# Projections of a hybrid attention layer dealt to eight column tiles, rows sent to heads by small transfers

### What does this kernel compute?

```python
D_MODEL, SEQ, HEAD_DIM, ROPE_DIM = 1024, 2048, 64, 16      # 16 sequences
NSA_HEADS, NSA_GROUPS, DIFF_HEADS, WINDOW, SLC_TOPK = 8, 2, 4, 512, 8

def rope_partial(t, pos):
    r1, r2, rest = t[..., :8], t[..., 8:16], t[..., 16:]
    return concatenate([r1 * cos - r2 * sin, r1 * sin + r2 * cos, rest])

def hybrid_mixer(x, ...):
    (q_nsa, k_c, v_c, k_s, v_s, k_w, v_w, g_nsa, q_df, k_df, v_df, g_merge) = split(x @ w_in)
    k_cmp, v_cmp = compress_blocks(k_c, ...), compress_blocks(v_c, ...)
    o_cmp, probs = compressed_attention(q_nsa, k_cmp, v_cmp)       # queries not rotated
    idx = select_blocks(probs, S)
    o_slc = selected_attention(rope(q_nsa), rope(k_s), v_s, idx)
    o_win = window_attention(rope(q_nsa), rope(k_w), v_w)
    y_a = gates[0] * o_cmp + gates[1] * o_slc + gates[2] * o_win
    y_b = diff_attention(rope(q_df), rope(k_df), v_df, ...)        # softmax 1 - lambda * softmax 2
    gm = sigmoid(g_merge)
    return (gm[0] * (y_a @ w_branch_a) + gm[1] * (y_b @ w_branch_b)) @ w_o

h = layer_norm(ALPHA * x + hybrid_mixer(x)); out = layer_norm(ALPHA * h + swiglu(h))
```

### What does the change do?

- np makes eight column tiles instead of ten (32 groups), na 48 filler groups instead of 56. No rotary column is projected twice. Each tile holds a part of all heads: the two halves of the rotary rows, rows 16 to 31, and rows 32 to 63.
- ScalarE copies each such tile whole from PSUM to a staging tile, VectorE rotates the rotary tiles, and transfers issued by SyncE send runs of 8, 16, 32 rows from there to each head: 64 transfers in np and 64 in na for a sequence, where before there were 24 and 32.
- A head's query tile Tq has rows 0 to 15 rotated, 16 to 63 plain, 64 to 95 the rotary dimensions unrotated (each of the two transfers brings 16 rows, 8 of them wanted), 96 to 127 the selection. The unrotated copy QU is gone. KE and KW hold zeros in rows 64 to 95, the compressed keys hold zeros where the rotated rows are. So compressed and window scores contract over 96 rows (before 128 and 64), selected scores over 128 where the selection acts (before 96) and over 96 in the first block of queries.
- The weights of tiles 4 to 7 are asked for before other loads in the second sequence. SyncE no longer takes part in the barrier at the end of np; TensorE waits for the transfers at the start of na, at its second group of heads, and at the start of da.
- The fillers of na come in another order, and are spread otherwise: 28 in its first half and 20 in its second, where before there were 24 and 32.

```diff
@@ -41,6 +41,14 @@
     return [b + 8 * r + i for r in range(2) for b in bases for i in range(8)]
 
 
+def _eight_heads(base):
+
+    heads = [base + 64 * h for h in range(8)]
+    middle = [b + 16 + i for b in heads for i in range(16)]
+    upper = [b + 32 + i for b in heads for i in range(32)]
+    return _rotary(heads), middle, upper[:128], upper[128:]
+
...
@@ -54,17 +62,20 @@
 def prep_shared(inp):
     w_in = np.asarray(inp["w_in"], np.float32)[0]
     out = {}
-    kcols = [OFF["k_s"], OFF["k_s"] + 64, OFF["k_w"], OFF["k_w"] + 64]
-    cols = _rotary(OFF["q_nsa"] + 64 * h for h in range(8)) + _rotary(kcols + kcols)
-    for name, w in (("k_c", 128), ("v_c", 128), ("q_nsa", 512), ("k_s", 128), ("k_w", 128)):
-        cols += list(range(OFF[name], OFF[name] + w))
+    cols = list(range(OFF["k_c"], OFF["k_c"] + 128)) + list(range(OFF["v_c"], OFF["v_c"] + 128))
+    ks, kw = [OFF["k_s"], OFF["k_s"] + 64], [OFF["k_w"], OFF["k_w"] + 64]
+    cols += [b + 32 + i for b in kw for i in range(32)] + [b + 16 + i for b in ks + kw for i in range(16)]
+    turned, middle, low, high = _eight_heads(OFF["q_nsa"])
+    cols += middle
+    for r in range(2):
+        cols += [b + 8 * r + i for b in ks + kw for i in range(8)] + [ks[r] + 32 + i for i in range(32)]
+    cols += turned + low + high
     out["wn"] = _by_tile(_kmajor(w_in[:, cols]), 128)
     cols = list(range(OFF["v_s"], OFF["v_s"] + 128)) + list(range(OFF["v_w"], OFF["v_w"] + 128))
     cols += list(range(OFF["g_nsa"], OFF["g_nsa"] + 24))
     out["wnv"] = _kmajor(w_in[:, cols])
-    cols = _rotary(OFF["q_df"] + 64 * h for h in range(8)) + _rotary(OFF["k_df"] + 64 * h for h in range(8))
-    for name in ("q_df", "k_df"):
-        cols += list(range(OFF[name], OFF[name] + 512))
+    q, k = _eight_heads(OFF["q_df"]), _eight_heads(OFF["k_df"])
+    cols = [c for part in (0, 1, 2, 3) for which in (q, k) for c in which[part]]
     out["wd"] = _by_tile(_kmajor(w_in[:, cols]), 128)
     out["wdv"] = _kmajor(w_in[:, OFF["v_df"]:OFF["v_df"] + 512])
...
@@ -81,7 +92,8 @@
     w1r = w1.reshape(2, 16, 128, 2, 128).transpose(0, 3, 2, 1, 4)
     out["w1"] = np.ascontiguousarray(w1r.reshape(4, 128, 16, 128))
     w2 = np.asarray(inp["cmp_w2"], np.float32)[0]
-    w2k = np.concatenate([w2[0], w2[0]], axis=1)
+    w2k = np.zeros((256, 96), np.float32)
+    w2k[:, 16:64], w2k[:, 64:72], w2k[:, 88:96] = w2[0][:, 16:64], w2[0][:, 0:8], w2[0][:, 8:16]
     out["w2k"] = _kmajor(w2k)
...
@@ -216,17 +228,16 @@
 
 
 
-TILES = [("c", 0), ("c", 1), ("k", 0), ("k", 1), ("r", 1), ("r", 0)] + [("q", j) for j in range(4)]
-WN_TILE = [2, 3, 8, 9, 1, 0, 4, 5, 6, 7]
+TILES = [("c", 0), ("c", 1), ("p", 0), ("p", 1), ("r", 1), ("r", 0), ("p", 2), ("p", 3)]
 
 
 def units_of(s):
 
     first = [(u, tg) for tg in range(4) for u in range(4)] if s == 0 else [(u, tg) for u in range(4) for tg in range(4)]
-    return [(*TILES[u], tg, u) for u, tg in first + [(u, tg) for u in range(4, 10) for tg in range(4)]]
-
-
-FREED = {"r": ("un_v",), "q": ("un_v",), "c": ("un_v", "un_a"), "k": ("un_v", "un_a")}
+    return [(*TILES[u], tg, u) for u, tg in first + [(u, tg) for u in range(4, 8) for tg in range(4)]]
+
+
+FREED = {"r": ("un_v",), "p": ("un_a",), "c": ("un_v", "un_a")}
 NPT = 6
 
...
@@ -294,19 +305,19 @@
     for n, st in enumerate(out):
         st["key"] = (s, n)
 
-    def pieces(m):
-        if m < 10 or 24 <= m < 32:
+    def pieces(i):
+        if i < 10 or 28 <= i < 36:
             return (4, 4)
-        return (2, 1, 2, 1, 2) if 16 <= m < 24 else (2, 2, 2, 2)
+        if i < 24:
+            return (2, 2, 2, 2) if i < 16 else (2, 1, 2, 1, 2)
+        return (2, 1, 1, 1, 1, 2) if i < 28 else (1,) * 8
 
     n = 0
-    for m in range(56):
-        if m == 24:
+    for i, m in enumerate(FILLS):
+        if i == 28:
             n = next(k for k, st in enumerate(out) if st.get("unit") == units[4])
-        if m == 16:
-            n = 76
         k = 0
-        for piece in pieces(m):
+        for piece in pieces(i):
             out[n]["fill"] = (m, k, k + piece)
             n, k = n + 1, k + piece
...
@@ -319,8 +330,13 @@
 
 
 
-DP_TILES = [(u, tg) for u in (0, 1, 2, 6, 3, 7, 4, 8, 5, 9) for tg in range(4)]
-DP_LOADS = [0, 1, 2, 6, 3, 7, 4, 8, 5, 9]
+DP_TILES = [(u, tg) for u in range(8) for tg in range(4)]
+DP_ORDER = [2, 3, 0, 1, 4, 5, 6, 7]
+
+
+
+FILLS = [*range(8), *(NTT + 4 * u + tg for u in DP_ORDER[:4] for tg in range(4)), *range(8, NTT),
+         *(NTT + 4 * u + tg for u in DP_ORDER[4:] for tg in range(4))]
 
 
...
@@ -438,19 +454,21 @@
     YB = place("yb", "YB", [128, 4, SEQ], BF16)
 
     region("nsa", 66, 142)
-    Tq, QU, KE, KW = [None] * 8, [None] * 4, [None] * 2, [None] * 2
+    Tq, KE, KW, stage = [None] * 8, [None] * 2, [None] * 2, [None] * 4
     for g in range(2):
         for h in range(4 * g, 4 * g + 4):
             Tq[h] = place("nsa", f"Tq{h}", [128, SEQ], BF16)
-        for j in range(2 * g, 2 * g + 2):
-            QU[j] = place("nsa", f"QU{j}", [128, SEQ], BF16)
         KE[g] = place("nsa", f"KE{g}", [128, SEQ], BF16)
-        KW[g] = place("nsa", f"KW{g}", [128, SEQ], BF16)
+        KW[g] = place("nsa", f"KW{g}", [96, SEQ], BF16)
+        if g == 0:
+            for i in range(2):
+                stage[i] = place("nsa", f"stage{i}", [128, SEQ], BF16)
     VSW = place("nsa", "VSW", [128, NTT, 4, 66], BF16)
     GT = place("nsa", "GT", [128, NTT, 24], F32)
-    kcmpL = [place("nsa", f"kcmpL{g}", [128, 128], BF16) for g in range(2)]
-    kcmpH = [place("nsa", f"kcmpH{g}", [128, 128], BF16) for g in range(2)]
+    kcmp = [place("nsa", f"kcmp{g}", [96, 128], BF16) for g in range(2)]
     VC = [place("nsa", f"VC{g}", [128, 98], BF16) for g in range(2)]
+    for i in range(2, 4):
+        stage[i] = place("nsa", f"stage{i}", [128, SEQ], BF16)
 
     region("rope", 175, 191)
...
@@ -459,13 +477,13 @@
     wbuf = [place("wbuf", f"wbuf{i}", [128, 8, 128], BF16) for i in range(4)]
     region("np0", 33.75, 66)
     region("np1", 142, 166)
+    Rr = [place("np0", f"Rr{i}", [128, SEQ], BF16) for i in range(2)]
     w1h = [place("np0", f"w1h{i}", [128, 16, 128], BF16) for i in range(4)]
-    Rr = [place("np0", f"Rr{i}", [128, SEQ], BF16) for i in range(2)]
...
@@ -502,7 +520,7 @@
     region("dwv", 191, 199)
     wdv = place("dwv", "wdv", [128, 8, 512], BF16)
     region("dr0", 170.5, 174.75)
-    region("dr1", 191, 199)
+    region("dr1", 41.75, 49.75)
     dtmpA = place("dr1", "dtmpA", [128, 512], F32)
     dtmpB = place("dr1", "dtmpB", [128, 512], F32)
...
@@ -580,7 +598,7 @@
 
     def end_stage(eng, name, s, k):
         eng.drain().then_inc(*tick("end_" + name, (s, k)))
-        for other in ("pe", "act", "dve", "pool", "sp"):
+        for other in ("pe", "act", "dve", "pool") if k == "np" else ("pe", "act", "dve", "pool", "sp"):
             if other != name:
                 eng.wait_ge(*at("end_" + other, (s, k)))
...
@@ -724,13 +740,19 @@
         g = 0 if eng is act else 1
         rows, p_, t0 = slice(64 * g, 64 * g + 64), pb(np_bank(s, n)), tg * 512
         eng.wait_ge(*at("proj", (s, n)))
-        if kind == "c":
-            each = p_[rows, :].rearrange("p (c q two) -> p q two c", q=8, two=2)
-            to = KC2[j][:, g, :, 32 * tg:32 * tg + 32]
-            copy(out=to[0:64], in_=each[:, :, 0, :])
-            copy(out=to[64:128], in_=each[:, :, 1, :]).then_inc(*tick(who, (s, n)))
-        else:
-            copy(out=(KE, KW)[j][g][0:64, t0:t0 + 512], in_=p_[rows, :]).then_inc(*tick(who, (s, n)))
+        each = p_[rows, :].rearrange("p (c q two) -> p q two c", q=8, two=2)
+        to = KC2[j][:, g, :, 32 * tg:32 * tg + 32]
+        copy(out=to[0:64], in_=each[:, :, 0, :])
+        copy(out=to[64:128], in_=each[:, :, 1, :]).then_inc(*tick(who, (s, n)))
+
+    def np_stage(s, n):
+
+        kind, j, tg, u = units_of(s)[n]
+        if tg == 0 and u >= 6:
+            act.wait_ge(*at(("put_k", "put_m")[j - 2], s))
+        to = stage[j % 2] if kind == "p" else stage[3 - j]
+        act.wait_ge(*at("proj", (s, n)))
+        act.copy(out=to[:, tg * 512:(tg + 1) * 512], in_=pb(np_bank(s, n))).then_inc(*tick("un_a", (s, n)))
 
     def act_np(s):
         if s == 0:
@@ -738,17 +760,14 @@
                 x_cast(s, tt)
         else:
             stored(act, s - 1, 9)
-        for n in range(40):
+        for n in range(32):
             kind, j, tg, u = units_of(s)[n]
             if s == 0 and n < 12:
                 x_cast(s, n + 4)
-            if s and n == 24:
-                act.wait_ge(*at("lnh", (s - 1, "ff", NTT - 1)))
-            if kind == "q":
-                act.wait_ge(*at("proj", (s, n)))
-                act.copy(out=QU[j][:, tg * 512:(tg + 1) * 512], in_=pb(np_bank(s, n))).then_inc(*tick("un_a", (s, n)))
-            elif kind != "r":
+            if kind == "c":
                 np_copies(act, act.copy, "un_a", s, n)
+            else:
+                np_stage(s, n)
         act.wait_ge(*at("vones", (s, 1)))
         for tt in range(NTT):
...
```

(214 more changed lines are left out.)

22 lines of the change are left out of this document (10 added, 12 removed).

### What does the profiler show before the change?

The page is one execution under the profiler, slowest core; times in us unless marked ns, Lnnn a source line. Parts: engine busy times, 40 slices in busy tenths (PEclk is TensorE's granted clock), DMA queues, the critical chain, the costliest instruction groups (busy, mean ns, idle before and its releaser), DMA issues.

```text
span 2501.2 us, 47501 instructions; the slowest of 8 cores (2493.1 to 2501.2 us)
## 1 busy us (share of the span) xinstructions
PE 2365.3 (95%) x15904; PEld 1174.7 (47%) x15904; DVE 1244.6 (50%) x2676; ACT 1145.5 (46%) x1497; POOL 759.7 (30%) x1445
## 2 busy tenths in 40 slices
PE   6988999999999999999989998999999999999997
PEld 3544445555444344444435444555554444444443
DVE  4846553465687212211775665525566961122137
ACT  4268789878223210011424787888861241101112
POOL 2034443343125200010750444433331351001027
PEclk9999999999999999999999999999999999999999
DMA  9410221511525721051983002124124346202402
GB/s 226 75 18 10 35 31 21 94 27 23 125 35 123 135 42 18 9 88 18 254 168 66 8 13 44 27 44 73 25 37 112 66 110 97 43 1 40 74 18 118
DMA packets 155563, 161.98 MB, mean 65 GB/s; under 512 B 100928, under 2 KB 106560, under 8 KB 154816
## 3 DMA queue, kind: packets, MB, share of 16 engines
q0 software_dynamic: 51328, 74.30, 19.9%
q1 hardware_dynamic: 104000, 84.64, 13.2%
HBM read 191.76 MB, written 16.78 MB: 83 GB/s over the span
## 4 chain that ended last, share of the span: by engine, by line
PE 81%; DVE 6%; ACT 5%; issue 4%; DMA 3%; POOL 1%; DVEq 0%; ACTq 0%; POOLq 0%; SPq 0%
PE ps L1750 12%; PE ps L1725 12%; PE ps L1730 12%; PE ps L589 8%; PE ps L959 8%; PE ps L1021 5%; PE ps L1288 4%; PE ps L1303 3%; PE ps L982 3%; PE ps L1631 3%; ACT PT L1052 3%; PE ps L1270 2%; PE ps L1013 2%; PE ps L1497 2%; PE ps L1489 2%
## 5 line engine op out<-in xcount | busy, mean ns | idle before, releaser
L1052 ACT ACTIVATE PT<-ps 128x1024 bf16<-128x1024 f32 (+2 forms) x496 | 442.2, 935 | 66.1 <-PE ps L959 57.2
L1761 ACT ACTIVATE sgt<-ps 128x512 bf16<-128x512 f32 x176 | 105.2, 598 | 650.5 <-PE ps L1725 650.5
L1782 DVE TENSOR_TENSOR AT<-ps,sgt 128x512 bf16<-128x512 f32 x176 | 121.7, 691 | 458.0 <-PE ps L1730 453.9
L1725 PE MATMUL ps<-h1T,wgub 128*128 128x512 bf16 x1408 | 336.6, 382 | 12.3 <-DMA h1T<-hbf 9.1
L1730 PE MATMUL ps<-h1T,wgub 128*128 128x512 bf16 x1408 | 333.6, 380 | 0.0
L1750 PE MATMUL ps<-WDN,AT 128*128 128x512 bf16 x1408 | 304.5, 379 | 0.0
L1333 ACT ACTIVATE DT<-ps 128x1024 bf16<-128x1024 f32 (+1 forms) x288 | 267.1, 977 | 70.2 <-PE ps L1270 70.1
L1078 POOL TENSOR_SCALAR_AFFINE_SELECT PT<-PT 128x128 bf16<-128x128 bf16 x512 | 153.3, 322 | 285.2 <-ACT PT L1052 282.5
L1725 PEld LDWEIGHTS ps<-h1T,wgub 128*128 128x128 bf16 x1408 | 138.1, 98 | 182.0 <-issue 18.9
L1730 PEld LDWEIGHTS ps<-h1T,wgub 128*128 128x128 bf16 x1408 | 138.0, 98 | 167.8 <-issue 3.5
L1750 PEld LDWEIGHTS ps<-WDN,AT 128*128 128x128 bf16 x1408 | 137.8, 98 | 166.1
(11 more groups left out here) (183 smaller groups left out, 3099.5 us busy)
## 6 DMA issues: line engine op xcount, KB each, us to landing
wgub<-wgu POOLq DMA_DIRECT2D x44, 512.0 KB, 6.1
z2acc<-x SPq DMA_DIRECT2D x32, 512.0 KB, 8.4
out<-z2acc SPq DMA_DIRECT2D x32, 512.0 KB, 2.9
mwbuf<-wgm POOLq DMA_DIRECT2D x48, 256.0 KB, 4.5
WDN<-wdn POOLq DMA_DIRECT2D x44, 256.0 KB, 14.5
xs<-x SPq DMA_DIRECT2D x16, 512.0 KB, 20.8
xf<-x SPq DMA_DIRECT2D x16, 512.0 KB, 5.2
wbuf<-wn POOLq DMA_DIRECT2D x20, 256.0 KB, 9.1
```

The lines of the kernel that those rows point to most:

```text
L1052: act.activation(out=PT[n % NPT][:, 0:w], in_=ps[:, b:b + 2, :].rearrange("p b q -> p (b q)")[:, 0:w], func=AF.Exp, scale=0.125).then_inc( ...
L1725: mm = pe.matmul(pb(b), lhsT=wgub[j % 3][:, k, 0:128], rhs=h1T[:, k, cs], start=k == 0, stop=k == 7)
```

### How long did it take before?

| | us |
|---|---|
| median of 3 runs | 2505.06 (2501.62 to 2506.35) |
| the profiled execution | 2502.77 |
| its span, slowest core (core 0) | 2501.2 |
| spans of the eight cores | 2493.1 to 2501.2 |
| TensorE (PE) busy | 2365.3 (95%) |
| VectorE (DVE) busy | 1244.6 (50%) |
| ScalarE (ACT) busy | 1145.5 (46%) |
| GpSimd (POOL) busy | 759.7 (30%) |
| chain that ended last: PE, DVE, ACT, issue, DMA | 81%, 6%, 5%, 4%, 3% |

### Faster or slower?

Run time went down by 1.6%.

The changed kernel takes 2463.99 us (median), the kernel before 2505.7 us in the same comparison: ratio 0.9837, 95% interval 0.9814 to 0.9859, so 42 us faster. One of the four runs of each kernel was a slow one that the medians hold and the ratios do not; over the fast runs alone the medians are 2463.87 and 2505.06 us, 41 us apart. The profiled execution took 2462.32 us; the span of its slowest core, core 7, is 2460.4 us. The time lies inside the range that was given (2434 to 2474), 13 us above the value of 2451.

A forecast was written before the change was run, and what follows sets the result against it. TensorE was taken as the bound, with VectorE beside it in the projections and ScalarE near the bound in attention's second half; 13 + 17 + 2 x 12 = 54 us off 2505 gave 2451 us, 8 in 10 between 2434 and 2474.

The forecast's parts named there:

- Projections: Projection stage: 8 of 40 matmul groups, query-tile copies and a weight wait go; 13 us off first sequence, 17 off second.
- Sparse attention: Attention stage of each sequence: 8 of 56 filler groups go; net 12 us less a sequence.
- Second half: Second half of the attention stage: fillers fall from 32 to 20, ScalarE then near the bound; 16 us less a sequence.
- the rows of the scores: Attention stage: local scores on 96 rows instead of 64 stream the same columns; nothing charged.
- First half: First half of the attention stage: four more fillers (7.0 us), partly in steps without any; 4 us more a sequence.
- The strongest rival: Projection stage: 64 row transfers land late for TensorE, 29 us delay a sequence, about 2509 us; no separate chance given.

### Why was the prediction right, and where its sum was off?

The direction and the range held: 54 us were forecast, 42 us measured (2505.7 to 2464.0 us). The main cause is that TensorE makes 32 groups of eight matmuls less, in stages where it was the bound or close to it. With 20 groups put back for each of the two sequences (8 in the projections, 12 in the second half of the sparse attention; four of the twelve had been moved into the first half and stay there as well), and nothing else changed, the kernel took 2493.0 us, 29 us more. As that is 40 groups for the 32 that are gone, it is rather an upper value for their share of the 42 us.

This kernel is still 13 us faster than the one before, and that has other causes. The projections stay 5.2 and 12.2 us shorter. In the second sequence TensorE had waited 8.4 us there for a projection weight, which is now asked for first; in the first it had waited 2.8 us for VectorE's last copy into the query tiles, which is gone. The rest of the 5.2 and 12.2 us is open. The sparse attention is 2.5 and 2.0 us longer, with four groups a sequence more than before.

- Projections, 13 and 17 us forecast: 15.8 and 15.9 us measured. Right in size, but not in its parts. In the first sequence the forecast took 13 us, nearly all of the matmuls' 13.9; put back, they cost 10.6 us, and 5.2 us came from elsewhere. In the second, two large terms cancel. Up to the compression 24.8 us went; then 8.9 us came back, as the stretch behind grew from 26.9 to 35.8 us. There the DMA engines are full (share 1.18) with weight loads and 64 row transfers together. With most of the row transfers held until the values' weights had landed, that stretch took 29.2 us and the kernel 2451.5 us. The prediction named this saturation as its reason for 17 and not 21 us. The Trainium skill, "DMA: Bandwidth & Descriptors", section "Issuing engines are not separate DMA queues", says that transfers started by different engines run on the same 16 DMA engines and interleave; the trace agrees: the value weights of GpSimd's queue needed 28.8 us to land while SyncE's transfers ran and 17.9 us when those stood back, and TensorE's wait for them fell from 7.8 to 0.7 us.
- Sparse attention, 12 us a sequence forecast, 6.5 and 7.4 us measured. This is the step that failed, with 10 of the 12 us that were missing. Its parts (the stage has 248 steps for a sequence, one exponential each):
  - Second half: 16 us forecast, 13.3 and 11.8 us measured (steps 124 to 247). Twelve groups less had been priced at 16 us; put back, their matmuls cost 10.5 and 8.8 us. The forecast had allowed for ScalarE coming near the bound, but not enough: over steps 172 to 236 ScalarE is busy 61.69 of 63.8 us, and the matmuls of a group are worth 0.8 us there, not 1.74. It had also read this half from a stretch of 160 us that reached 8 us into the next stage; cut at step 124 it was 155 us, with TensorE busy 149.70.
  - That the half came as near as it did is luck, owed to a term that the forecast put at nothing, the rows of the scores (see the point on contraction). And it missed the queue: 48 row transfers at 0.61 to 0.68 us each kept the output transposes from issuing until 322.1 us, and VectorE and then TensorE stood. With 16 of them issued behind the transposes, steps 156 to 172 fell by 4.4 and 6.0 us and the kernel took 2452.1 us. The forecast had looked for late transfers only where TensorE waits for the rows themselves. The harm came to other work on the same queue.
  - First half: 4 us more forecast, 5.6 and 3.4 us measured. The size held for a wrong reason. It had charged four further groups of TensorE work at about 1 us each. In truth the steps 44 to 84, with 6.4 groups more, would be only 2.4 us longer, but eight rotations moved there with them: cut from 2.75 to 1.08 us of VectorE each, they let these steps fall from 54.4 to 42.5 us and the kernel to 2437.6 us. In the kernel before the same cut gained only 3.5 us a sequence. The order of the fillers was not priced at all, and it put 2.75 us blocks of VectorE ahead of closings that TensorE waits for, 3.83 us in one case. The matmuls hide in time in which TensorE had been idle (busy 34.93 of 40.3 us in these steps before), and the steps behind (84 to 124, with fewer groups and no rotations, 8 us shorter) give the rest back.
- Contraction over 96 and 128 rows instead of 64 and 96, charged with nothing: right for the matmul itself, wrong for what stands around it. A window score of 512 columns is 391 ns with 96 rows after the change and 395 ns with 64 before; a selected one 386 ns with 128 rows and 393 ns with 96. The Trainium skill, "TensorE: Matmul & The Clock Gate", section "LDWEIGHTS (loading the stationary operand)", says that a weight load costs by its columns and not by the contraction rows; the trace agrees, with 96 ns for 96 rows and 94 ns for 64 before the change. But each change from a matmul on 64 rows to one on 96 or 128, or back, took 0.098 us of TensorE in the kernel before, and a change between 96 and 128 rows takes under 0.01 us. With the window scores on 96 rows 176 such changes a sequence are gone, 17 us of TensorE's time, 8.5 us of it in the half that TensorE bounded. In steps 172 to 236, with as many matmuls as before and TensorE busy throughout in both, the kernel with the matmuls put back took 70.3 us against 75.0, and 3.9 us of that are these changes. What the whole 17 us are worth no run isolates.
- The strongest rival, late rows that cost TensorE 29 us a sequence: did not happen. No wait of TensorE for these rows shows. The row transfers of the projections cost 6.6 us on the DMA engines, in the second sequence; those of the sparse attention 4.4 and 6.0 us on the queue.

The two remedies for the transfers, tried one at a time, brought the kernel down by 11 us (order on the queue) and 10 us (transfers held back) by their ratios to the kernel before (each uncertain by some 5 us), of which the stretches they act on show 10.4 us (steps 156 to 172 of both sequences) and 6.6 us. They were not tried together.

### What carries over to other kernels?

Work taken from TensorE is worth its full time only until the next engine is the bound: price each stretch by what is left on both, here 0.8 us for the matmuls of a group of 1.74 us. When fillers are reordered, look at what else moves with them: the same cut in VectorE's work saved 3.5 us in one order and 12 us in another, as it stood ahead of the closings of accumulators. For small transfers count their issue time on the queue, and ask who else stands in that queue. And count how often TensorE changes between matmuls on 64 rows and on more: zero rows that fill 64 up to 96 cost no time here and saved each of these changes.

### What had not been expected of the hardware

Sixteen transfers of 8 rows of 4 KB took 10.68 us of SyncE's queue, 0.67 us each; eight of 16 rows took 4.87 us, 0.61 each; four of 32 rows 2.41 us, 0.60 each. So between 32 and 128 KB it is the number of transfers that counts there, not the bytes. The value weights, 560 KB, took 28.8 us from issue to landing while 6.4 MB moved in 34 us. And a change between matmuls on 64 rows and on 96 or 128 took 0.098 us, in the sparse attention before the change and in the differential attention of both kernels, where there are 144 of them for a sequence.
